# Rotary halves swapped by transfers inside SBUF in place of a permutation matmul

**Profile.** The page is one execution under the profiler, slowest core; times in us unless marked ns, Lnnn a source line. Parts: engine busy times, 40 slices in busy tenths (PEclk is TensorE's granted clock), DMA queues, the critical chain, the costliest instruction groups (busy, mean ns, idle before and its releaser), DMA issues.

```text
span 1121.7 us, 19671 instructions; the slowest of 8 cores (1118.7 to 1121.7 us)
## 1 busy us (share of the span) xinstructions
PE 1085.4 (97%) x6896; PEld 591.7 (53%) x6896; DVE 509.5 (45%) x807; ACT 478.0 (43%) x904; POOL 95.5 (9%) x133
## 2 busy tenths in 40 slices
PE   3999999999999999999999999999999999999997
PEld 2857565558765885444444444444444444444443
DVE  4753657665367675343447777222111111222222
ACT  5535577766576666322225888211111111222221
POOL 6620000000000000001000000111111000000000
PEclk9999999999999999999999999999999999999999
DMA  9951211121132205616005751655555220343331
GB/s 238 209 84 20 39 20 20 20 39 20 20 57 39 41 3 85 122 20 94 1 1 176 219 151 57 94 75 75 76 76 76 39 37 1 99 121 109 110 108 57
DMA packets 31918, 82.66 MB, mean 74 GB/s; under 512 B 4016, under 2 KB 4272, under 8 KB 31696
## 3 DMA queue, kind: packets, MB, share of 16 engines
q0 software_dynamic: 18768, 36.31, 22.4%
q1 hardware_dynamic: 13056, 45.10, 13.7%
HBM read 100.93 MB, written 16.78 MB: 105 GB/s over the span
## 4 chain that ended last, share of the span: by engine, by line
PE 85%; ACT 6%; DVE 3%; issue 3%; DMA 2%; ACTq 0%; DVEq 0%; SPq 0%
PE ps L664 48%; PE ps L912 14%; PE ps L732 7%; PE ps L802 3%; PE ps L863 2%; PE ps L857 2%; PE ps L744 2%; ACT arena L1049 2%; PE ps L707 2%; DMA arena<-x 2%; PE ps L825 1%; PE ps L830 1%; ACT arena L978 1%; DVE arena L1263 1%; PE ps L834 1%
## 5 line engine op out<-in xcount | busy, mean ns | idle before, releaser
L664 PE MATMUL ps<-arena 128*128 128x512 bf16 x2944 | 673.7, 379 | 2.0 <-ACT arena L978 0.9
L664 PEld LDWEIGHTS ps<-arena 128*128 128x128 bf16 x2944 | 284.9, 98 | 323.3 <-issue 4.6
L912 PE MATMUL ps<-arena 128*128 128x512 bf16 x704 | 152.1, 379 | 0.0
L1289 DVE TENSOR_TENSOR arena<-ps,arena 128x512 bf16<-128x512 f32 x76 | 52.6, 692 | 207.5 <-PE ps L664 206.8
L1099 ACT ACTIVATE arena<-ps 128x512 f32<-128x512 f32 x76 | 45.4, 597 | 213.0 <-PE ps L664 212.9
L1000 ACT ACTIVATE arena<-ps 128x512 bf16<-128x512 f32 x160 | 95.3, 596 | 65.0 <-PE ps L802 62.8
L912 PEld LDWEIGHTS ps<-arena 128*128 128x128 bf16 x704 | 68.9, 98 | 83.1
L978 ACT ACTIVATE arena<-ps 64x512 bf16<-64x512 f32 (+1 forms) x134 | 79.5, 593 | 50.7 <-PE ps L707 49.4
L732 PE MATMUL ps<-arena 128*128 128x256 bf16 x768 | 97.1, 279 | 1.4 <-ACT arena L978 1.0
L1154 DVE TENSOR_TENSOR arena<-ps,arena 128x512 bf16<-128x512 f32 x96 | 66.4, 692 | 70.3 <-PE ps L664 69.6
L1176 DVE TENSOR_TENSOR arena<-arena 128x512 bf16<-128x512 bf16 x160 | 65.8, 420 | 54.8 <-ACT arena L1000 53.8
(11 more groups left out here) (86 smaller groups left out, 825.8 us busy)
## 6 DMA issues: line engine op xcount, KB each, us to landing
arena<-x SPq DMA_DIRECT2D x32, 512.0 KB, 6.7
y<-arena SPq DMA_DIRECT2D x31, 512.0 KB, 3.9
arena<-y SPq DMA_DIRECT2D x16, 512.0 KB, 5.4
arena<-w_qk POOLq DMA_DIRECT2D x24, 256.0 KB, 6.3
arena<-w_fg POOLq DMA_DIRECT2D x22, 256.0 KB, 5.3
arena<-w_fu POOLq DMA_DIRECT2D x22, 256.0 KB, 7.2
arena<-w_fd POOLq DMA_DIRECT2D x11, 512.0 KB, 9.4
arena<-w_gt POOLq DMA_DIRECT2D x16, 256.0 KB, 5.9
```

Source lines behind the costliest of these rows:

```text
L664: m = e.matmul(where(key), lhsT=lhs, rhs=rhs, start=(c == 0), stop=(c == 7))
L912: m = e.matmul(where(key), lhsT=hid[f][:, i * 128:(i + 1) * 128], rhs=Wd[:, f, HALF[half]], start=(f == 0), stop=(f == NF - 1))
L1289: e.tensor_tensor(out=hid[f][:, tb * 512:(tb + 1) * 512], in0=where(("ff", f, tb, 1)), in1=sring[n % 4], op=ALU.mult).then_inc(taken(("ff" ...
```

**Starting point.**

- median of 3 runs: 1123.31 us (1123.15 to 1148.31)
- profiled execution, its time: 1123.27 us
- its span, slowest core (others): 1121.7 us (1118.7 to 1121.7)
- TensorE matmul: 1085.4 us busy, 97%, 6896 instructions
- TensorE weight load: 591.7 us, 53% (overlaps the matmuls)
- VectorE / ScalarE / GpSimd: 509.5 us / 478.0 us / 95.5 us (45%, 43%, 9%)
- granted TensorE clock, slowest core: 0.997 of full speed
- chain that ended last: TensorE 85%, ScalarE 6%, VectorE 3%, DMA 2%
- DMA issue to landing, median: `w_qk` 256 KB 6.3 us, `y` store 512 KB 3.9 us

**Task.**

```python
def apply_rope(x, cos, sin):
    half = HEAD_DIM // 2                                   # HEAD_DIM = 64
    rot = jnp.concatenate([-xf[..., half:], xf[..., :half]], axis=-1)
    return xf * cos[None, :, None, :] + rot * sin[None, :, None, :]
...
    h = rms_norm(x, norm_mix_pre[l])
    u_pool, q, k, v, g_pool, g_attn = jnp.split(h @ w_in[l], split_pts, axis=-1)
    q, k = apply_rope(q, cos, sin), apply_rope(k, cos, sin)    # 24 heads each
    # 3 groups of 8 heads, windows/dilations (128,1), (512,4), (2048,16): keys gathered by stride
    o, lse = dilated_window_attention(q[:, :, hs], k[:, :, hs], v[:, :, hs], dil, radius)
```

**Patch.** The permutation matmul and the copy out of its bank go. The sin product is written to `ks` (bf16, SBUF), the cos product to `kc` (f32, SBUF), and with that the bank is free. Four transfers from SBUF to SBUF, issued on SyncE's queue, copy the 32-partition quarters of `ks` crosswise into `ksw`; the sign is now in the sin table. Then `kc + ksw` is written in the group's token order: for queries by VectorE in one instruction, for keys by GpSimd in one instruction per head. `kc`, `ks` and `ksw` have three buffers each, most of them where slots of the weight ring were, and so the ring holds two units, and a unit's weights are loaded when the unit two before it is done.

```diff
     def qk_step(self, u, m, tb):
...
-        self.dve.append(("sin", u, m, tb))
-        self.dve.append(("cos", u, m, tb))
+        n = len(self.blocks)
+        while any(t[2] == ("add", n - 3) for t in self.held):
+            self.flush_held(self.held[0][0])
...
+        self.dve.append(("sin", n))
+        self.dve.append(("cos", n))
+        self.sp.append(("swap", n))
         self.made[("u", u)] += 1
-        self.charge("dve", 0.69)
-        self.turning.append(((u, m, tb), self.charge("dve", 0.70) + 1.0, k))
         self.open_bank.remove(k)
+        swapped = self.charge("dve", 0.69) + 4.0 / 0.2155
+        self.free_at[k] = self.charge("dve", 0.69)
         if m == 1 and tb == 3:
-            self.pool.append(("w_qk", u + 4) if u + 4 < 12 else ("w_gt", u - 8))
+            self.pool.append(("w_qk", u + 2) if u + 2 < 12 else ("w_gt", u - 10))
+        if m == 1:
+            self.pool.append(("add", n))
+            self.unit_done[u] = self.charge("pool", 2.4, swapped)
+        else:
+            def add():
+                self.dve.append(("add", n))
+                self.charge("dve", 0.69, swapped)
+
+            self.later(swapped, add, ("add", n))
...
-                elif kind == "rot":
-                    _, u, mq, tb = step
-                    e.wait_ge(*taken(("qk", u, mq, tb)))
-                    q = plan.order_of[("qs", (u, mq, tb))] % 3
-                    e.matmul(where(step), lhsT=rotR, rhs=qs[q], start=False, stop=True,
-                             skip_group_check=True).then_inc(full(step)[0], 1)
...
+        def rotated(n, h):
+
+            u, m, tb = plan.blocks[n]
...
+            to = (KT[u % 4][h] if m else QT[u % 4])[pr, :]
+            of = [kc[n % 3][pr, :], ksw[n % 3][pr, :]]
...
-                elif kind == "qk_out":
...
-                    a = e.activation(out=to, in_=of, func=AF.Copy)
...
                     if n >= 3:
-                        before = [q for q, at in plan.order_of.items() if q[0] == "qs" and at == n - 3][0][1]
-                        e.wait_ge(*full(("rot", *before)))
-                    e.tensor_tensor(out=qs[n % 3], in0=where(key), in1=sinT[tb], op=ALU.mult)
+                        e.wait_ge(swapped[n % 3], 64 * (n // 3))
+                    e.tensor_tensor(out=ks[n % 3], in0=where(key), in1=sinT[tb], op=ALU.mult).then_inc(ks_done, 1)
                 elif kind == "cos":
...
-                    e.tensor_tensor(out=where(key), in0=where(key), in1=cosT[tb], op=ALU.mult).then_inc(taken(key)[0], 1)
...
+                    if n >= 3:
+                        e.wait_ge(*rotated_upto(n - 3))
+                    e.tensor_tensor(out=kc[n % 3], in0=where(key), in1=cosT[tb], op=ALU.mult).then_inc(taken(key)[0], 1)
+                elif kind == "add":
+                    n = step[1]
+                    u, m, tb = plan.blocks[n]
+                    e.wait_ge(swapped[n % 3], 64 * (n // 3 + 1))
+                    e.wait_ge(*taken(("qk", u, m, tb)))
+                    if u >= 4 and tb == 0:
                         e.wait_ge(*full(("S", unit_end[u - 4])))
...
+                    to, of = rotated(n, 0)
+                    e.tensor_tensor(out=to, in0=of[0], in1=of[1], op=ALU.add).then_inc(q_done, 1)
...
+                elif kind == "add":
...
+                    e.wait_ge(swapped[n % 3], 64 * (n // 3 + 1))
...
+                    for h in range(2):
+                        if plan.added[n] + h:
+                            e.wait_ge(rope_done, plan.added[n] + h)
+                        to, of = rotated(n, h)
+                        e.tensor_tensor(out=to, in0=of[0], in1=of[1], op=ALU.add).then_inc(rope_done, 1)
                 elif kind == "w_qk":
-                    e.wait_ge(*full(("qk", step[1] - 4, 1, 3)))
+                    e.wait_ge(*full(("qk", step[1] - 2, 1, 3)))
                     load_qk(step[1])
...
+            for _, n in plan.sp:
+                u, m, tb = plan.blocks[n]
+                e.wait_ge(ks_done, n + 1)
+                if n >= 3:
+                    e.wait_ge(*rotated_upto(n - 3))
+                for p in range(0, 128, 32):
+                    e.dma_start(out=ksw[n % 3][p ^ 32:(p ^ 32) + 32, :], in_=ks[n % 3][p:p + 32, :]).then_inc(swapped[n % 3], 16)
```

More of the change, by code:

```diff
@@ L19 @@
 POOL_R = (1, 2, 4, 8)
-ARENA_WORDS = 52900
+ARENA_WORDS = 52992
 _CACHE = {}
@@ L58, in __init__ @@
         self.n_order = defaultdict(int)
+        self.blocks = []
+        self.added = [0]
+        self.q_added = [0]
         self.start()
@@ L75, in start @@
         self.skew = 0.0
-        self.busy = {"act": 0.0, "dve": 0.0}
+        self.busy = {"act": 0.0, "dve": 0.0, "pool": 0.0}
         self.held = []
-        self.turning = []
         self.banks = [2, 3, 4, 5, 6, 7]
@@ L81, in start @@
         self.n_bank = 0
-        self.n_qs = 0
         self.open_bank = []
@@ L132, in flush_held @@
             self.held.pop(0)[1]()
[L134 to L146, removed]
     def bank(self):
@@ L151, in bank @@
             self.n_bank += 1
-            while any(t[2] == k for t in self.turning):
-                self.flush_turns(1)
-            return k
[L155 to L158, removed]
+            return k
+        k = min((k for k in self.banks if k not in self.open_bank), key=lambda k: self.free_at.get(k, 0.0))
         self.stall(self.free_at.get(k, 0.0))
@@ L173, in run @@
             self.clock += took
-            self.flush_turns()
+            self.flush_held(self.now())
         return True
@@ L185, in qk_step @@
                 yield 1.0
-        self.number("qs", (u, m, tb))
-        self.dve.append(("sin", u, m, tb))
-        self.dve.append(("cos", u, m, tb))
+        n = len(self.blocks)
+        while any(t[2] == ("add", n - 3) for t in self.held):
+            self.flush_held(self.held[0][0])
+        self.blocks.append((u, m, tb))
+        self.added.append(self.added[n] + 2 * m)
+        self.q_added.append(self.q_added[n] + 1 - m)
+        self.dve.append(("sin", n))
+        self.dve.append(("cos", n))
+        self.sp.append(("swap", n))
         self.made[("u", u)] += 1
-        self.charge("dve", 0.69)
-        self.turning.append(((u, m, tb), self.charge("dve", 0.70) + 1.0, k))
         self.open_bank.remove(k)
+        swapped = self.charge("dve", 0.69) + 4.0 / 0.2155
+        self.free_at[k] = self.charge("dve", 0.69)
         if m == 1 and tb == 3:
-            self.pool.append(("w_qk", u + 4) if u + 4 < 12 else ("w_gt", u - 8))
+            self.pool.append(("w_qk", u + 2) if u + 2 < 12 else ("w_gt", u - 10))
[7 more added lines that the diff above has]
+            self.later(swapped, add, ("add", n))
+        if n == 95:
+            self.pool += [("w_gt", 2), ("w_gt", 3)]
         yield 1.0
@@ L252, in grp_step @@
     def grp_step(self, g, tb):
-        if g == 0 and tb == 0:
-            self.flush_turns(1000)
         k = self.bank()
@@ L281, in scores @@
             assert self.run(1.0, lambda: self.pick(i))
-        if any(t[0][0] == u for t in self.turning):
-            self.flush_turns(1000)
+        while any(t[2] and t[2][0] == "add" and self.blocks[t[2][1]][0] == u for t in self.held):
+            self.flush_held(self.held[0][0])
         self.stall(self.unit_done.get(u, 0.0))
@@ L317, in values @@
             h = jp * 2 + hh
-            while any(t[2] == c for t in self.held):
+            while any(t[2] == ("close", c) for t in self.held):
                 self.flush_held(self.held[0][0])
@@ L326, in close @@
                 self.charge("dve", 0.69, at)
-            self.later(at + 3.0, close, c)
+            self.later(at + 3.0, close, ("close", c))
     def pick(self, i):
@@ L495, in build_program @@
     c_cs = din("c_cs", (32, 4096))
-    c_pk = din("c_pk", (128, 1728))
+    c_pk = din("c_pk", (128, 1664))
     c_icnt = din("c_icnt", (1, 64))
@@ L510, in sems @@
             return [sem("%s%d" % (name, i)) for i in range(n)]
+        swapped = sems("swapped", 3)
+        ks_done = sem("ks_done")
+        q_done = sem("q_done")
+        rope_done = sem("rope_done")
         filled = sems("filled", 8)
@@ L556, in taken, with rotated_upto @@
             return emptied[k], n_empty + 1
+        def rotated_upto(n):
+            return (rope_done, plan.added[n + 1]) if plan.blocks[n][1] else (q_done, plan.q_added[n + 1])
         def latest(keys):
@@ L604, in build_program @@
         masks = bfv(O_C1, 1280)
-        qs = [bfv(O_C1 + 1280 + i * 256, 256) for i in range(3)]
+        kc = [f32v(O_WR + 2048 + i * 512, 512) for i in range(3)]
+        ks = [bfv(o, 256) for o in (O_WR + 3584, O_WR + 3840, O_C1 + 1280)]
+        ksw = [bfv(o, 256) for o in (O_C1 + 1536, O_C1 + 1792, A + 38912)]
         den = [f32v(O_C1 + 2048 + i * 512, 512) for i in range(2)]
@@ L692, in _ @@
                     key = step[:4]
-                    s = (u % 4) * 2 + mq
+                    s = (u % 2) * 2 + mq
                     if c == 0:
@@ L697, in _ @@
                         if tb == 0:
```

(91 more changed lines are left out.)

10 lines of the change are left out of this document (3 added, 7 removed).

**Estimate beforehand.** The prediction took TensorE to bound the stretch, busy 271.3 of 280 us: 1123.3 - 20.7 = 1102.6 us, and 3 us of new stalls made about 1105 us, range 1097 to 1130.

**Effect.** Run time went up by 7.0%.

The changed kernel takes 1201.85 us (median), the kernel before 1123.23 us beside it: the ratio is 1.0697, 95% interval [1.0673, 1.0721]. It is 7% slower. Against the 1102.6 us that the removed matmuls alone would give, 99 us are lost. Some executions, one of the four here (1308.83 us), were slowed at a lower granted clock, and they count in no ratio here and in no median that they would move by over 1 us.

What follows compares the result with a forecast made beforehand.

Steps and rivals of the forecast that it cites:

- 96 matmuls at 0.216 us leave TensorE, 20.7 us: On TensorE: one rotation matmul less for each of 96 blocks, 0.216 us each, saves 20.7 us, giving 1102.6 us.
- A half key block takes 0.5 to 1.3 us on GpSimd: Key sums on GpSimd: 0.5 to 1.3 us per half block, priced from a fill of 2048 elements at 1.81 us.
- VectorE stays under 80% busy, and the sums just fit: On VectorE: 48 added query sums at 0.69 us each, 33 us in 280 us, leave it under 80% busy.
- A swap takes 2 to 4 us: A block's four transfers between product and sum: 2 to 4 us, judged from a 512 KB store landing in 3.9 us.
- Three buffers cover 7 us, and that just holds: Dense-part blocks some 2.4 us apart: three buffers cover about 7 us, just holding for queries, tight for keys.
- 3 us of new stalls, mostly at first scores: Allowance for added latency, mostly at a unit's first scores: 3 us, bringing the forecast to about 1105 us.
- The strongest other side: Swaps of 6 us or more stall VectorE's sums, about 1 us per block: 1150 to 1200 us; slower by over 2%: 0.14.

**Why the prediction was wrong.**

The forecast was 1105 us, 20.7 us saved and 3 us of stalls; the kernel took 1201.85 us, 99 us more than the 1102.6 us that the removed matmuls alone would give. The main cause of the loss is that the new way of a block, product, four transfers, sum, is slower than TensorE makes blocks, and its slowest part is the sums into keys on GpSimd: with those cut to 16 of 512 columns the kernel took 1154.8 us, 47 us less. The transfers come next: with key sums in natural token order, leaving them out took the kernel from 1166.9 to 1134.5 us, 32 us. These are 79 of the 99 us if they add, which no run tried together. The last 20 us were not isolated; VectorE's 53 us of query sums, work that it did not have before, are a likely place that no run tested.

- *96 matmuls at 0.216 us leave TensorE, 20.7 us.* This agrees with all that was seen (6800 matmuls where there were 6896), but no run shows its price alone. Over the whole span TensorE idled 76 us more and was busy 23 us longer than was to be expected, with a granted clock of 0.90 to 0.98 between 56 and 560 us where it had been 1.00; together these are the 99 us.
- *A half key block takes 0.5 to 1.3 us on GpSimd.* This step failed. It was read off a fill, which has no input and no stride. The sums took 1.15 us in token order, but about 1.8 and 2.05 us where `kc` and `ksw` are read with a step of 4 or 16 elements, as two units in three need: 3.7 to 4.1 us a block. In token order throughout, the kernel took 1166.9 us, so the strides alone are 35 us. The Trainium skill, "GPSIMD Engine Reference", section "Performance pitfalls for Q7 kernels", says that reading with a step of over 8 bytes costs about half as much again; the trace agrees for `kc` at a step of 16 bytes (+57%), and at 64 bytes it shows more (+78%).
- *VectorE stays under 80% busy, and the sums just fit.* Its share was right, 104 of 140 us, and told nothing: its instructions stand in a fixed order, and it stood 30 us in front of cos products whose buffer a key sum still held. Query sums took 1.09 us, not 0.69, also where GpSimd did next to nothing. And the 58 masks of 160 that overlap a key sum took 1.16 us on average, the others 0.42; with key sums on VectorE all took 0.42. That GpSimd's sums hold VectorE's masks up was not in the forecast at all. The Trainium skill, "SBUF — State Buffer", section "Who interferes with whom", states it: a VectorE instruction with two SBUF inputs contends with a GpSimd one that reads SBUF. The trace agrees; the sin and cos products, which have one input in PSUM, took the same 0.68 us beside sums or not.
- *A swap takes 2 to 4 us.* Too short: from the end of the sin product to the last landing it took 3.8 us at the least, 4.8 us in the median and up to 12.1. The issue was left out: 0.575 us each, four in a row on one queue, then 1.9 us to land. Landing took up to 8.5 us, and every one of over 4.1 us had a weight load in flight beside it.
- *Three buffers cover 7 us, and that just holds.* It did not. A strided key block took 8.5 us at the least from the start of its sin product to the end of its sum, and 12.1 us in the median; its buffer `kc` was held for 11.5 us in the median, so three buffers pass such a block in 3.8 us, about GpSimd's 3.7 to 4.1 us. In the kernel before, blocks came 2.4 us apart. Here a shortfall of rate looked like one of place: with the order changed so that units have at least 10.8 us of other work before their first scores, those waits vanished, TensorE waited for VectorE instead, and the kernel took 1198.7 us.
- *3 us of new stalls, mostly at first scores.* 40 us there, waiting for the last key sum, and as much again elsewhere.
- *The strongest other side, near 1150 to 1200 us by late swaps holding up VectorE's query sums.* The size was about right and the place wrong, which is luck: VectorE waited only 6 us at query sums. It became true only when key sums were taken away (27 us).

Moving the key sums to VectorE did not save the change either: 1207.4 us. That engine then worked 121 of 140 us and stood 31 us at transfers, and the transfers' issues and landings came to 36% of the chain that ended last between 60 and 480 us, from 21%.

**What to carry to other kernels.**

When a step of the bound engine is replaced by a path over other engines and a queue, compare rates: add up the whole way of one block, issues one by one, divide it by the buffers, and set that, and the time its slowest engine needs for a block, against the distance between blocks in the densest stretch, not the mean one. Price a GpSimd operation by one with the same number of inputs and the same strides, and look at what VectorE does beside it. If waits move when the order is changed and the time stays, look for the slow stage, not for a better order.

**What the runs showed of the hardware.**

- GpSimd's sum of 64x512 (f32 and bf16 to bf16) took 1.15 us in order, about 1.8 us read with a step of 4, 2.05 us with a step of 16.
- VectorE's masks, two SBUF inputs, took 1.16 us on average and up to 2.28 us beside a GpSimd sum instead of 0.42; products with one input in PSUM took 0.68 us beside one or not.
- An SBUF-to-SBUF transfer of 32 KB takes 0.575 us of SyncE's queue to issue and 1.9 us to land, up to 8.5 us where weight loads were in flight.
- After waits of 2.7 and 1.3 us TensorE ran at the lower of its two clock levels (granted clock 0.50), where five matmuls took 2.34 us instead of 1.24.
